# A mixer and mixture-of-experts layer on one core: an earlier branch on TensorE, rows of scale and offset by products, and the last normalization shared between three engines

## The chip, the cores and the metric

The kernel runs on one core of a Trainium2 chip. The metric is the device time of one execution in microseconds; the median of a few runs stands for it. One execution of the same program was taken by the hardware profiler, and the rows below are from it.

## The reference

One layer of an encoder, in float32, for 256 tokens of 1024 channels. All that matters here is how its two halves end and what lies between them:

```
h = HybridMixer(x)                      # attention and pooling, merged by gates, times w_out
x = layer_norm(alpha * x + h, ln1_g, ln1_b)
h = topk_moe(x, ...)                    # each token to 4 of 32 experts
x = layer_norm(alpha * x + h, ln2_g, ln2_b)

layer_norm(x, g, b) = (x - mean) * rsqrt(var + 1e-5) * g + b        # over the 1024 channels
expert e:  gu = xb @ w_gu[e] + b_gu[e]                               # 1024 -> 2048
           act = (clip(up) + 1) * gate * sigmoid(1.702 * gate)
           y = act @ w_down[e] + b_down[e]                           # 1024 -> 1024
```

Each expert has 12 MB of float32 weights (8 MB gate and up, 4 MB down), so the 32 experts have 384 MB.

## The kernel before

Tokens lie on the 128 partitions in two tiles (`t` = 0, 1), `xs[:, t, :]`. The five engines run programs of their own and meet at semaphores.

**Weights.** SyncE (SP) issues nearly all transfers, in one fixed order. `arena` is a ring of 23 places of 1 MB. While the mixer ends, single places are handed over to the experts' weights (`take_over`); after that, the loop over `ORDER[HALVES:]` waits on `half_free`, which TensorE raises when it has read a place, and issues the next load of 1, 2 or 4 places (2 up to the sixth expert, then 4, and 1 again in the last pair of experts). Behind the weights come the two rows of the last normalization, `ln2_gain` and `ln2_shift`, and then the output in four pieces.

**Experts.** They go in pairs, `pair(q)`, `q` = 0 to 14, and `last_pair()`. At most 64 tokens of an expert are taken in this first round. TensorE gathers their rows by products with a selection matrix (`gather`), multiplies by gate and up (`gate_up`), transposes the result of VectorE's `activate` (`turn_act`), multiplies by down (`down`), and adds the result back to tokens by another product (`combine`) into the four banks of `wide`. If an expert has over 64 tokens, further rounds follow, in a branch that every engine decides by `most_i`, known since the start of the experts. In TensorE's program the comparison stands between `last_pair()` and `ending()`: `If(over <= CAP)` holds `ending()`, and `Else` the further rounds and another copy of `ending()`. In this data no expert has over 64 tokens.

**The end.** The last expert's down weights come in four pieces; `last_half(h, part)` multiplies by them, the bias first, ScalarE copies each half (`ye_of`), and `last_combine(t, h)` adds it. VectorE takes the statistics of each finished bank (`last_stats`), adds epsilon to the variance (`variance`), ScalarE takes the root (`root`), and `finish(t)` on VectorE does reciprocal, (z - mean) * gain, and times 1/std plus offset, for two tiles by two halves; behind each piece SyncE issues its output.

**The first normalization.** Its scale and offset lie in `cols`, one channel per partition, for the transposed tokens of the first pair. For `xs` itself, rows repeated over all partitions are needed: `ln_b` and `ln_g`, each a broadcast load of 512 KB into free rooms, which VectorE multiplies and adds over `xs` after it has made the first experts' input. `gained` then lets `gather(1)` and `activate(0)` go on. TensorE issues three products by zeros (`keep_busy`) while VectorE chooses the second tile's experts (`chosen`), between the products of the router and those that rank the chosen tokens (`rank1_ps`).

Of the kernel before, what the change touches and what calls it, by code (L numbers as in the profile page):

```python
# [49 lines left out]
LATER = 8  # L50
HALF = 2 * D
# [100 lines left out]
def build_layer(nc, x, x_t, w_last, w_in, columns, b_v, sinks, b_gates, w_o_attn, w_pool_mix, w_o_pool, w_out, ln1_g, ln1_b,  # L152
                w_router, b_router, w_gu, biases, w_down, ln2_g, ln2_b, out):
    ctx = ExitStack()
    with ctx:
# [23 lines left out]
        unit_col = sb("unit_col", [P, 2])  # L179
# [52 lines left out]
        ending_free = number(NE - 2, 0) + ENDING + 1 - half_of(NE - 2, 0)[0] + 1  # L232
        ln2_gain, ln2_shift = room(NORM2)[:, 0:D], room(NORM2)[:, D:2 * D]
# [8 lines left out]
        ln_g, ln_b = flat[:, 1024:2048], work[:, 512:1536]  # L242
# [18 lines left out]
        sig = gate_ps[:, :]  # L261
        gate1_ps, up1_ps = wide[:, 0, :], wide[:, 1, :]
# [23 lines left out]
        ln1_in = sem("ln1_in")  # L286
# [70 lines left out]
        moe_done = sem("moe_done")  # L357
        out_done = sem("out_done")
# [42 lines left out]
        def _(sp):  # L401
# [116 lines left out]
            after("wo", "P7")  # L518
            sp.dma_start(ln_b, ln1_b[0].partition_broadcast(P)).then_inc(ln1_in, 16)
            sp.wait_ge(logits_ready, NT)  # L520
            sp.dma_start(ln_g, ln1_g[0].partition_broadcast(P)).then_inc(ln1_in, 16)
# [60 lines left out]
        def _(act):  # L582
# [184 lines left out]
        def _(pe):  # L767
# [223 lines left out]

            def gather_first(t, part):
# [92 lines left out]
            keep_busy(gate_ps, 3)  # L1085
# [112 lines left out]
            def pair(q):  # L1198
# [62 lines left out]
            def last_pair():  # L1261
# [20 lines left out]
                pe.wait_ge(spreadT_ready, q + 2)  # L1282
# [675 lines left out]
```

## Time and profile before

| | us |
|---|---|
| median of 3 runs (lowest, highest) | 1101.92 (1101.62, 1102.41) |
| the profiled execution, its own time | 1103.21 |
| its span, from first to last instruction | 1101.4 |
| TensorE busy | 1044.8 (95%) |
| VectorE busy | 318.1 (29%) |
| ScalarE busy | 102.4 (9%) |
| bytes moved | 437.84 MB, mean 398 GB/s |

The profiled execution's time is 1.8 us above its span, which is what lies around it. Busy is the time in which an engine executed; PE is TensorE, DVE is VectorE, ACT is ScalarE, SPq is SyncE's sequencer, PEld is TensorE's loading of the stationary operand. A product of two float32 operands has two records each for load and product, one in bfloat16 has one. A DMA share of 1.00 means that all 16 DMA engines moved data all the time.

### The profile page before, as it was taken

Reading aid. Unit: us, or ns where it says so; the run is one execution under the profiler, and the core shown is the slowest. Engines: PE = TensorE matmul, PEld = TensorE weight load, DVE = VectorE, ACT = ScalarE, POOL = GpSimd, SP = SyncE. Lnnn points to the kernel's source line nnn. Section 1 sums busy time; section 2 is a strip of 40 time slices with the busy share of each in tenths; the row PEclk is TensorE's granted clock in tenths of the full one; section 3 lists DMA queues with packets and bytes.
Section 4 is the critical chain, followed back from the end, with each engine's and each line's share of the span. In section 5 each row is a group of like instructions: output and inputs, shape, how many; then the busy total and the mean of one; then the engine's idle time right before and its main releaser. Section 6 shows DMA issues by size and latency. Waiting matters only on the chain.

```text
span 1101.4 us, 11089 instructions
## 1 busy us (share of the span) xinstructions
PE 1044.8 (95%) x4894; PEld 540.4 (49%) x4894; DVE 318.1 (29%) x540; ACT 102.4 (9%) x168; POOL 5.0 (0%) x17
## 2 busy tenths in 40 slices
PE   9999999999999999998989899999989898989996
PEld 7855445355555646463534355453535352636442
DVE  2898887421221212111212112121111211212023
ACT  0021111110101000000000001010101010000001
POOL 1000000000000000000000000000000000000000
PEclk9999999999999999999999999999999999999998
DMA  9934797999999999999999999999999999999994
GB/s 280 414 133 197 298 421 279 387 428 428 426 431 431 434 427 431 434 427 431 429 430 432 430 429 434 423 436 430 427 435 433 425 434 428 430 432 426 419 421 180
DMA packets 29795, 437.84 MB, mean 398 GB/s; under 512 B 3728, under 2 KB 4304, under 8 KB 6480
## 3 DMA queue, kind: packets, MB, share of 16 engines
q1 hardware_dynamic: 29344, 436.86, 94.2%
q8 instruction: 41, 0.67, 0.3%
q10 hardware_dynamic: 400, 0.23, 0.1%
q14 instruction: 10, 0.08, 0.0%
HBM read 435.80 MB, written 1.05 MB: 397 GB/s over the span
## 4 chain that ended last, share of the span: by engine, by line
PE 54%; DMA 41%; DVE 3%; SPq 1%; issue 0%; ACT 0%; DVEq 0%
DMA arena<-in_w_gu_dram 36%; PE bank L1131 22%; PE bank L885 9%; PE bank L1179 8%; PE wide L1112 5%; DMA arena<-in_w_down_dram 2%; DMA arena<-in_w_in_dram 2%; PE bank L1104 2%; PE bank L807 1%; PE wide L1131 1%; PE bank L1023 1%; PE bank L1144 1%; PE bank L1301 1%; SPq L430 1%; DVE feat L1788 0%
## 5 line engine op out<-in xcount | busy, mean ns | idle before, releaser
L1131 PE MATMUL bank<-arena,feat 128*64 128x512 f32 x1984 | 449.0, 603 | 38.7 <-DMA arena<-in_w_gu_dram 38.1
L1131 PEld LDWEIGHTS bank<-arena,feat 128*64 128x64 f32 x1984 | 207.1, 139 | 260.2 <-issue 158.7
L1768 DVE TENSOR_SCALAR work<-bank 128x512 f32<-128x512 f32 x31 | 21.4, 692 | 410.0 <-PE bank L1131 410.0
L1179 PE MATMUL bank<-arena,feat 128*64 128x512 f32 x480 | 108.9, 594 | 0.0
L1179 PE MATMUL bank<-arena,work 128*64 128x512 f32 x480 | 106.3, 595 | 2.5 <-DVE work L1782 2.5
L1788 DVE COPY feat<-bank 64x512 f32<-64x512 f32 x31 | 21.4, 689 | 246.4 <-PE bank L1165 246.4
L1179 PEld LDWEIGHTS bank<-arena,feat 128*64 128x64 f32 x480 | 62.4, 137 | 33.3
L710 ACT ACTIVATE bank<-work 128x512 f32<-128x512 f32 x31 | 18.7, 602 | 536.5 <-DVE work L1768 536.5
L1179 PEld LDWEIGHTS bank<-arena,work 128*64 128x64 f32 x480 | 33.1, 137 | 66.9 <-issue 60.0
L885 PE MATMUL bank<-arena,work 128*128 128x512 f32 x144 | 63.9, 593 | 0.0
L1104 PEld LDWEIGHTS bank<-work,xs 128*128 128x128 f32 x480 | 54.7, 192 | 9.4 <-issue 9.4
L1104 PE MATMUL bank<-work,xs 128*128 128x128 f32 x480 | 57.6, 278 | 0.0
L1112 PE MATMUL wide<-feat,work 128*128 128x512 f32 x120 | 56.0, 605 | 0.0
L807 PE MATMUL bank<-feat,arena 128*128 128x256 f32 x192 | 42.4, 381 | 1.3 <-DMA arena<-in_w_in_dram 1.2
L885 PEld LDWEIGHTS bank<-arena,work 128*128 128x128 f32 x144 | 27.0, 190 | 32.6 <-issue 32.5
L807 PEld LDWEIGHTS bank<-feat,arena 128*128 128x128 f32 x192 | 36.2, 190 | 7.0 <-DMA arena<-in_w_in_dram 2.1
L716 ACT ACTIVATE feat<-bank 64x512 f32<-64x512 f32 x31 | 18.4, 593 | 211.4 <-PE bank L1165 211.4
L1112 PEld LDWEIGHTS wide<-feat,work 128*128 128x128 f32 x120 | 21.6, 189 | 31.7 <-issue 31.7
L1023 PE MATMUL bank<-bias,sel 96*64 96x512 bf16 x124 | 34.0, 385 | 0.0
L885 PE MATMUL bank<-arena 128*128 128x512 f32 x60 | 27.6, 598 | 0.0
L1165 PE MATMUL bank<-bias,sel 96*64 96x512 bf16 x62 | 24.3, 391 | 0.0
L1770 DVE TENSOR_SCALAR work<-bank 128x512 f32<-128x512 f32 x31 | 21.4, 692 | 8.7 <-PE bank L1023 8.5
(203 smaller groups left out, 576.5 us busy)
## 6 DMA issues: line engine op xcount, KB each, us to landing
arena<-in_w_gu_dram SPq DMA_DIRECT2D x42, 4096.0 KB, 44.7
arena<-in_w_down_dram SPq DMA_DIRECT2D x21, 4096.0 KB, 46.6
arena<-in_w_gu_dram SPq DMA_DIRECT2D x40, 1024.0 KB, 24.5
arena<-in_w_gu_dram SPq DMA_DIRECT2D x18, 2048.0 KB, 18.2
arena<-in_w_down_dram SPq DMA_DIRECT2D x9, 2048.0 KB, 19.7
arena<-in_w_down_dram SPq DMA_DIRECT2D x16, 1024.0 KB, 20.8
arena<-in_w_in_dram SPq DMA_DIRECT2D x14, 1024.0 KB, 25.7
arena<-in_w_gu_dram SPq DMA_DIRECT2D x4, 3072.0 KB, 46.5
```

The costliest lines, as they stand in the source:

```text
L710: act.activation(to, gate_c, ACT.Sigmoid, scale=SW_ALPHA).then_inc(sig_ready, 1)
L807: mm = pe.matmul(ps[:, i * SEQ:(i + 1) * SEQ], weight(k, i), rhs(k), start=(k == 0), stop=(k == ks - 1))
L885: mm = pe.matmul(ps[:, :], lhs[:, k, :], w[:, k, :], start=(start and k == 0), stop=(k == n - 1), skip_group_check=True)
L1023: return pe.matmul(ps[half * CAP:(half + 1) * CAP, :], select(i, e), bias3[:, col:col + 512], start=start, stop=not start)
L1104: mm = pe.matmul((turn_ps, down_ps)[k // 4][:, (k % 4) * P:(k % 4 + 1) * P], xs[:, t, k * P:(k + 1) * P], pick[:, t, :, :], start=(t == 0) ...
L1112: return pe.matmul(wide[:, 2 * t + half, :], spreadT[:, t, half, :], ye[half], start=start, stop=stop, skip_group_check=True)
L1131: mm = pe.matmul(ps[half * CAP:(half + 1) * CAP, :], xg[:, k, i, :], w[:, col:col + 512], start=(k == 0 and j == 3), stop=(last and j < 3))
L1165: return pe.matmul(down_ps[part:part + CAP, :], select(i, e), bias3[:, 2 * D + half * 512:2 * D + (half + 1) * 512], start=start, stop=not ...
L1179: mm = pe.matmul(down_ps[part:part + CAP, :], acts[:, k % 4, k // 4, :], w[:, (k % 2) * D + half * 512:(k % 2) * D + (half + 1) * 512], st ...
L1768: dve.tensor_scalar(gate_c, gate_ps[:, :], SW_LIMIT, None, ALU.min).then_inc(gate_clamped, 1)
L1770: dve.tensor_scalar(up_c, up_ps[:, :], -SW_LIMIT, SW_LIMIT, ALU.max, ALU.min).then_inc(up_clamped, 1)
L1788: dve.tensor_copy(ye[1][part, :], down_ps[part, :]).then_inc(ye2_ready, 1)
```

## The change

1. The loads of `ln_b` and `ln_g` are gone. `rows_of(col, b)` makes such a row by eight float32 products: a column of `cols`, repeated 128 times as the stationary operand, times the identity, into two banks of `wide`. The scale's stand where the products by zeros stood; the offset's stand in the middle of the second expert's `gate_up`. VectorE multiplies `xs` by the scale before `activate(0)` and adds the offset before `activate(1)`. A new wait (`gain_used`) keeps TensorE from opening the second expert's banks before the scale is read.
2. TensorE's comparison moves from behind the last pair to behind pair 11 (`BRANCH_AT = 12`), and is turned round: `If(over > CAP)` holds the last four pairs, the further rounds and the end; `Else` holds the last four pairs and the end.
3. The biases of the last expert's down product are put first by `open_last()` ahead of the last wait in `last_pair()`; the first half's bank is `gate_ps` in place of `down_ps`.
4. Epsilon is added by the bias operand of ScalarE's root, not by an instruction of VectorE, in both normalizations.
5. The last normalization: VectorE does (z - mean) * gain for all four pieces; for three of them 1/std and the offset come from TensorE, as the product of a diagonal matrix of 1/std (made by ScalarE) with the piece, on top of the product of the identity with the offset; ScalarE copies the result out of PSUM. The fourth piece stays on VectorE. The order of the output follows.

The diff, cut to its core:

```diff
-            after("wo", "P7")
-            sp.dma_start(ln_b, ln1_b[0].partition_broadcast(P)).then_inc(ln1_in, 16)
-            sp.wait_ge(logits_ready, NT)
-            sp.dma_start(ln_g, ln1_g[0].partition_broadcast(P)).then_inc(ln1_in, 16)
...
-                for i, cut in enumerate(halves):
-                    sp.wait_ge(normed, 2 * t + i + 1)
-                    sp.dma_start(out[0, t * P:(t + 1) * P, cut], xs[:, t, cut]).then_inc(out_done, 16)
+            for signal, count, t, half in ((normed2, 1, 1, 0), (normed2, 2, 1, 1), (normed, 1, 0, 1), (normed2, 3, 0, 0)):
+                sp.wait_ge(signal, count)
+                sp.dma_start(out[0, t * P:(t + 1) * P, halves[half]], xs[:, t, halves[half]]).then_inc(out_done, 16)
...
-                act.activation(rstd[:, i % NT, :], rstd[:, i % NT, :], ACT.Sqrt).then_inc(std_ready, 1)
+                act.activation(rstd[:, i % NT, :], mv[:, i % NT, 1:2], ACT.Sqrt,
+                               bias=unit_col[:, 2:3]).then_inc(std_ready, 1)
...
-                for h, ps in enumerate((down_ps, up_ps)):
+                for h, ps in enumerate((gate_ps, up_ps)):
                     act.wait_ge(last_down, h + 1)
                     act.activation(ye_of[h], ps[:, :], ACT.Copy).then_inc(last_rows, 1)
                 root(NT)
                 root(NT + 1)
+                for t in range(NT):
+                    act.wait_ge(inverse, t + 1)
+                    act.activation(scale2[t], ident[:, :], ACT.Copy, scale=rstd[:, t, :]).then_inc(scale_set, 1)
+                for i, (t, half, ps) in enumerate(norm_ps):
+                    act.wait_ge(scaled, i + 1)
+                    act.activation(xs[:, t, halves[half]], ps[:, :], ACT.Copy).then_inc(normed2, 1)
...
+            def rows_of(col, b):
+
+                for k in range(KD):
+                    mm = pe.matmul(wide[:, b + k // 4, (k % 4) * P:(k % 4 + 1) * P],
+                                   cols[:, col + k:col + k + 1].to_broadcast([P, P]), ident[:, :], start=True, stop=True,
+                                   skip_group_check=True)
+                return mm
...
-            keep_busy(gate_ps, 3)
+            rows_of(33, 0).then_inc(gain_rows, 1)
...
+                    pe.wait_ge(gain_used, 1)
                     open_gate_up(1, n + 1, second_pieces)
-                    gate_up(1, n + 1, second, second_pieces, lambda: turn_act(n))
+
+                    def middle():
+                        turn_act(n)
+                        rows_of(41, 2).then_inc(shift_rows, 1)
+
+                    gate_up(1, n + 1, second, second_pieces, middle)
...
+                pe.wait_ge(actT_ready, NE)
+                open_last()
...
+            last_ps = (gate_ps, up_ps)
+
+            def open_last():
+
+                for h, ps in enumerate(last_ps):
                     pe.matmul(ps[0:CAP, :], select(1, NE - 1), bias3[:, 2 * D + h * 512:2 * D + (h + 1) * 512],
                               start=True, stop=False, skip_group_check=True)
+
+            def last_half(h, part):
+
+                ps = last_ps[h]
...
-            for q in range(NE // 2 - 1):
-                pair(q)
-            pe.wait_ge(flag_ready, 1)
-            over = pe.value_load(most_i[0:1, 0:1], min_val=0, max_val=SEQ)
-            last_pair()
+            def closing():
+
+                for q in range(BRANCH_AT, NE // 2 - 1):
+                    pair(q)
+                last_pair()
...
-                pe.wait_ge(actT_ready, NE)
...
+                pe.wait_ge(ln2_in, 2 * 16)
+                for _, half, ps in norm_ps:
+                    pe.matmul(ps[:, :], ident[:, :], ln2_shift[:, halves[half]],
+                              start=True, stop=False, skip_group_check=True)
+                for i, (t, half, ps) in enumerate(norm_ps):
+                    pe.wait_ge(scale_set, t + 1)
+                    pe.wait_ge(centred, i + 1)
+                    pe.matmul(ps[:, :], scale2[t], xs[:, t, halves[half]], start=False, stop=True,
+                              skip_group_check=True).then_inc(scaled, 1)
+
+            for q in range(BRANCH_AT):
+                pair(q)
+            pe.wait_ge(flag_ready, 1)
+            over = pe.value_load(most_i[0:1, 0:1], min_val=0, max_val=SEQ)
+            with pe.If(over > CAP):
+                closing()
...
+                open_last()
+                ending()
+            with pe.Else():
+                closing()
                 ending()
...
-                dve.tensor_scalar(rstd[:, t, :], mv[:, t, 1:2], EPS, None, ALU.add).then_inc(var_ready, 1)
+                dve.sem_inc(var_ready, 1)
...
-            dve.wait_ge(ln1_in, 2 * 16)
-            for t in range(NT):
-                then(dve.tensor_tensor(xs[:, t, :], xs[:, t, :], ln_g, ALU.mult))
-                ins = dve.tensor_tensor(xs[:, t, :], xs[:, t, :], ln_b, ALU.add)
-                if t == 0:
-                    then(ins)
-            ins.then_inc(gained, 1)
+            def row_step(t, b, op):
+
+                return dve.tensor_tensor(xs[:, t, :], xs[:, t, :],
+                                         wide[:, b:b + 2, :].rearrange("p b n -> p (b n)"), op)
+
+            dve.wait_ge(gain_rows, 1)
+            then(row_step(0, 0, ALU.mult))
+            then(row_step(1, 0, ALU.mult))
+            dve.sem_inc(gain_used, 1)
...
+                        dve.wait_ge(shift_rows, 1)
+                        then(row_step(0, 2, ALU.add))
+                        then(row_step(1, 2, ALU.add))
+                        dve.sem_inc(gained, 1)
...
-            dve.wait_ge(gained, 1)
...
-            def finish(t):
-                invert(NT + t)
-                for half, cut in enumerate(halves):
-                    then(dve.scalar_tensor_tensor(out=xs[:, t, cut], in0=wide[:, 2 * t + half, :], scalar=mv[:, t, 0:1],
-                                                  in1=ln2_gain[:, cut], op0=ALU.subtract, op1=ALU.mult))
-                    dve.scalar_tensor_tensor(out=xs[:, t, cut], in0=xs[:, t, cut], scalar=rstd[:, t, :],
-                                             in1=ln2_shift[:, cut], op0=ALU.mult, op1=ALU.add).then_inc(normed, 1)
+            def centre(t, half):
+
+                return dve.scalar_tensor_tensor(out=xs[:, t, halves[half]], in0=wide[:, 2 * t + half, :],
+                                                scalar=mv[:, t, 0:1], in1=ln2_gain[:, halves[half]],
+                                                op0=ALU.subtract, op1=ALU.mult)
...
-                finish(t)
+                invert(NT + t)
+                dve.sem_inc(inverse, 1)
+            for t, half, _ in norm_ps:
+                centre(t, half).then_inc(centred, 1)
+            then(centre(0, 1))
+            dve.scalar_tensor_tensor(out=xs[:, 0, halves[1]], in0=xs[:, 0, halves[1]], scalar=rstd[:, 0, :],
+                                     in1=ln2_shift[:, halves[1]], op0=ALU.mult, op1=ALU.add).then_inc(normed, 1)
```

## Rows read from the trace of the kernel before

**Rows 1.** Engines and DMA by stretch; columns as the answer names them, the last DMA's GB/s.
```profile
200.00:300.00 100.00, 99.66 (x500) 49.54 (x498) 29.67 (x68) 8.37 (x14) 0.00 (x0) 1.00 1.01 426
...
500.00:600.00 100.00, 92.32 (x424) 40.43 (x422) 15.64 (x34) 5.38 (x9) 0.00 (x0) 0.98 1.00 430
...
1000.00:1101.00 101.00, 88.45 (x411) 43.60 (x407) 23.54 (x44) 8.86 (x15) 0.00 (x0) 0.97 0.86 357
```

**Rows 2.** Waits of TensorE for transfers, 840 to 1030 us.
```profile
PE bank L1131 <- DMA arena<-in_w_gu_dram: 13.9, 7, 2.5
```

**Rows 3.** Issues of SyncE behind the weights of the mixer, in order of time.
```profile
189.24 0.33 SPq L521 DMA_DIRECT2D feat<-in_ln_g_dram  x1
...
195.30 0.33 SPq L469 DMA_DIRECT2D arena<-in_w_down_dram  x1
```

**Rows 4.** Engines and DMA in half microseconds.
```profile
195.50:196.00 0.50, 0.50 (x6) 0.24 (x4) 0.00 (x0) 0.47 (x3) 0.00 (x0) 1.00 0.11 41
...
196.00:196.50 0.50, 0.50 (x6) 0.24 (x4) 0.00 (x0) 0.50 (x1) 0.00 (x0) 1.00 0.91 147
```

**Rows 5.** The chain that ended last, 189 to 199 us: start, duration, what.
```profile
189.21 0.97 PE bank L996 x8
...
190.19 0.65 PE bank L771 x3
...
191.54 1.17 PE bank L996 x8
...
192.73 0.47 ACT feat L696
...
193.34 5.37 PE bank L1131 x24
```

**Rows 6.** The gathers of all pairs, from the costliest groups of the page.
```profile
L1104 PE MATMUL bank<-work,xs 128*128 128x128 f32 x480 | 57.6, 278 | 0.0
```

**Rows 7.** Two weight loads of SyncE, and the first one's time to landing.
```profile
L469 SPq DMA_DIRECT2D arena<-in_w_gu_dram x1: 328/328/328, 221.8 to 221.8; - x1
...
arena<-in_w_gu_dram SPq DMA_DIRECT2D x1, 2048.0 KB, 14.7
...
L469 SPq DMA_DIRECT2D arena<-in_w_gu_dram x1: 332/332/332, 229.5 to 229.5; - x1
```

**Rows 8.** TensorE, in order of time, where the thirteenth pair begins.
```profile
858.39 7.09 PE L1131 MATMUL bank<-arena,feat 128*64 128x512 f32 x32 [1.65 <-DMA arena<-in_w_gu_dram]
```

**Rows 9.** TensorE's last step, behind its jump over the other branch.
```profile
L155 PEldq DRAIN  x1: 68/68/68, 1093.2 to 1093.2; - x1
```

**Rows 10.** The mixer's products in the chain, 61 to 89 us.
```profile
61.48 27.70 PE bank L885 x64
```

**Rows 11.** The chain that ended last, 1079 to 1099 us.
```profile
1079.97 0.33 PE bank L1295
...
1092.90 0.76 DVE xs L1870
...
1094.44 0.67 DVE xs L1870
...
1098.24 0.75 DVE xs L1872
```

**Rows 12.** The end in order of time: products, copy, reciprocal, issues of the output.
```profile
1085.60 1.13 PE L1309 MATMUL wide<-arena 128*128 128x512 f32 x2
...
1088.53 2.84 PE L1309 MATMUL wide<-arena 128*128 128x512 f32 x6
...
1088.64 0.60 ACT L750 ACTIVATE arena<-bank 128x512 f32<-128x512 f32 x1 [4.25 <-PE bank L1301]
...
1092.71 0.16 DVE L1648 RECIPROCAL rstd<-rstd 128x1 f32<-128x1 f32 x1
...
1094.47 4.88 SPq L545 DMA_DIRECT2D out_dram<-xs  x4
```

**Rows 13.** A stretch of the end, columns as in the first group, the clock before the last two.
```profile
1094.00:1096.00 2.00, 0.00 (x0) 0.00 (x0) 1.93 (x4) 0.00 (x0) 0.00 (x0) 0.85 0.33 124
```

More of the change, by code:

```diff
@@ L50 @@
 LATER = 8
+BRANCH_AT = 12
 HALF = 2 * D
@@ L149, in landings, with build_layer @@
     return at
-def build_layer(nc, x, x_t, w_last, w_in, columns, b_v, sinks, b_gates, w_o_attn, w_pool_mix, w_o_pool, w_out, ln1_g, ln1_b,
+def build_layer(nc, x, x_t, w_last, w_in, columns, b_v, sinks, b_gates, w_o_attn, w_pool_mix, w_o_pool, w_out,
                 w_router, b_router, w_gu, biases, w_down, ln2_g, ln2_b, out):
@@ L178, in build_layer @@
         br_row = sb("br_row", [P, NE])
-        unit_col = sb("unit_col", [P, 2])
+        unit_col = sb("unit_col", [P, 3])
         wsum = sb("wsum", [P, 2, NE])
@@ L232, in build_layer @@
         ending_free = number(NE - 2, 0) + ENDING + 1 - half_of(NE - 2, 0)[0] + 1
+        scale2 = [work[:, t * P:(t + 1) * P] for t in range(NT)]
         ln2_gain, ln2_shift = room(NORM2)[:, 0:D], room(NORM2)[:, D:2 * D]
@@ L241, in build_layer @@
         up_c = work[:, 512:1024]
-        ln_g, ln_b = flat[:, 1024:2048], work[:, 512:1536]
         spreadT = work[:, 1024:1536].rearrange("p (t h q) -> p t h q", t=NT, h=2)
@@ L261, in build_layer @@
         sig = gate_ps[:, :]
+        norm_ps = ((1, 0, turn_ps), (1, 1, down_ps), (0, 0, gate_ps))
         gate1_ps, up1_ps = wide[:, 0, :], wide[:, 1, :]
@@ L285, in build_layer @@
         normed = sem("normed")
-        ln1_in = sem("ln1_in")
+        gain_rows = sem("gain_rows")
+        gain_used = sem("gain_used")
+        shift_rows = sem("shift_rows")
         ln2_in = sem("ln2_in")
@@ L357, in build_layer @@
         moe_done = sem("moe_done")
+        centred = sem("centred")
+        inverse = sem("inverse")
+        scale_set = sem("scale_set")
+        scaled = sem("scaled")
+        normed2 = sem("normed2")
         out_done = sem("out_done")
@@ L1289, in last_pair @@
                                   start=False, stop=False, skip_group_check=True)
-            def last_half(h, part):
-                ps = (down_ps, up_ps)[h]
-                if part == 0:
+            last_ps = (gate_ps, up_ps)
+            def open_last():
+                for h, ps in enumerate(last_ps):
                     pe.matmul(ps[0:CAP, :], select(1, NE - 1), bias3[:, 2 * D + h * 512:2 * D + (h + 1) * 512],
                               start=True, stop=False, skip_group_check=True)
+            def last_half(h, part):
+                ps = last_ps[h]
                 w, got, count, freed = ring_spot(NE - 1)(KD + 2 * h + part)
@@ L1329, in ending @@
                     last_combine(t, 1)
-            with pe.If(over <= CAP):
-                ending()
-            with pe.Else():
+                pe.wait_ge(ln2_in, 2 * 16)
[13 more added lines that the diff above has]
+                closing()
                 pe.sem_inc(down_done, 1)
@@ L1513, in _ @@
             done[0] += 1
+            dve.memset(unit_col[:, 2:3], EPS).then_inc(dve_step, 1)
+            done[0] += 1
             dve.wait_ge(router_in, 2 * 16)
@@ L1748, in _ @@
                                   cols[:, 33 + k:34 + k], cols[:, 41 + k:42 + k], ALU.mult, ALU.add).then_inc(xg_high, 1)
-            dve.wait_ge(ln1_in, 2 * 16)
-            for t in range(NT):
-                then(dve.tensor_tensor(xs[:, t, :], xs[:, t, :], ln_g, ALU.mult))
-                ins = dve.tensor_tensor(xs[:, t, :], xs[:, t, :], ln_b, ALU.add)
-                if t == 0:
-                    then(ins)
-            ins.then_inc(gained, 1)
+            def row_step(t, b, op):
[5 more added lines that the diff above has]
+            dve.sem_inc(gain_used, 1)
             def pick_pair(q):
@@ L1882, in _ @@
             for t in range(NT):
-                finish(t)
-INS = ["x", "x_t", "w_last", "w_in", "columns", "b_v", "sinks", "b_gates", "w_o_attn", "w_pool_mix", "w_o_pool", "w_out", "ln1_g", "ln1_b",
+                invert(NT + t)
[5 more added lines that the diff above has]
+                                     in1=ln2_shift[:, halves[1]], op0=ALU.mult, op1=ALU.add).then_inc(normed, 1)
+INS = ["x", "x_t", "w_last", "w_in", "columns", "b_v", "sinks", "b_gates", "w_o_attn", "w_pool_mix", "w_o_pool", "w_out",
        "w_router", "b_router", "w_gu", "biases", "w_down", "ln2_g", "ln2_b"]
```

## The prediction

> **What bounds the kernel now.** I read the table of stretches first. From 200 us on, the DMA engines are busy all the time at 426 to 430 GB/s, with TensorE at 99.7% in 200 to 300 us and only at 92% in 500 to 600 us [rows 1]. The table of waits says why: TensorE waits for weights, 13.9 us in seven waits between 840 and 1030 us [rows 2]. A pair of experts is 24 places of the ring, 25.17 million bytes, and at 430 GB/s takes the transfers 58.5 us; TensorE, busy 92.3 of 100 us in that stage, needs 54 us of it at most. So it gains on the transfers from 200 us on until it has used up what had landed, and from there on the stream of weights sets the pace. The stream's end is set by two things alone: when it started without a break, and how many bytes it has. TensorE's work in between is free as long as places of the ring are freed before the stream runs dry.
>
> When did it start? The issues of SyncE and the half microseconds show it. The second row load is issued at 189.24 us, and the next transfer, the first that waits for the experts' own reading of the ring, at 195.30 us [rows 3]. Between 195.5 and 196.0 us the DMA engines are almost idle (share 0.11, 41 GB/s), and then they start again [rows 4]. So everything issued earlier, both row loads too, is over by 196 us. The start of the unbroken stream is TensorE's first freed place, 195.3 us, and that hangs on a chain of TensorE and VectorE without slack: gather, products by zeros (L771), ranks, gather, ScalarE's copy, first gate and up product at 193.34 us [rows 5].
>
> **Rows by products, the scale's.** They stand where L771 stood, on that chain. The costliest groups have the same kind of product (128x128 stationary, 128 columns, float32): 15 gathers of 16 products in 480 records [rows 6], so a product is two passes. Eight passes take 0.97 us in the chain where they run unhindered, and 1.17 us where they wait [rows 5]. Eight products are 16 passes: 1.95 us (2.3 at most) against the 0.65 us of L771 [rows 5]. The ranks come 1.3 us later, and all behind them: +1.3 us (bounds +1.1 and +1.7). Queued behind it on TensorE are the ranks, the second gather and the first expert; VectorE's choice, ScalarE's copy and SyncE's first load wait for those. Epsilon in ScalarE's root takes an instruction out of the first normalization, but the tokens' second tile waits there for TensorE's router products: 0, at best -0.15.
>
> **The row loads.** They are 1.05 MB, which is 2.4 us of a full stream. They were through before the idle half microsecond [rows 4], and the stream behind it starts at TensorE's signal. I take 0; -2.4 us is the other bound.
>
> **The offset's rows and VectorE's steps.** 1.95 us of TensorE in the middle of the second expert. The places freed behind it come 1.95 us later to a stream that is by then fed ahead: the load issued at 221.8 us took 14.7 us to land, at 236.5 us, and the next one was issued at 229.5 us [rows 7], 7 us earlier. A load needs some 3 us from issue to its first bytes and its landing beyond the transfer itself, at most (the lone one of 195.3 us moved bytes at 196.0 us [rows 3, 4]); 4 us of cover are left, 2 after the delay. Cost 0 with that cover, +1.95 us without. VectorE has the same elements to pass as before, now from PSUM, 2.6 us for two tiles and one row (an estimate from 0.67 us for 512 columns [rows 11]). Behind the offset's rows TensorE has half an expert to do, 32 passes, 7 us at the rate of 24 in 5.37 us [rows 5], before `activate(1)` can start; and the scale is multiplied while the first expert's later passes run, so that the new wait for it (`gain_used`), with the second expert queued behind it, ends before TensorE comes to it. Both 0.
>
> **The comparison.** Before, it is passed without a jump into `ending()`: the chain has the bias at 1079.97 us as TensorE's own work and no wait ahead of it [rows 11]; 0 is gained there, at best 0.3. Now it is a jump over four pairs and the further rounds. What such a jump costs is seen once: TensorE's last product ends at 1088.53 + 2.84 = 1091.37 us [rows 12], and its last step behind the jump over `Else` comes at 1093.2 us [rows 9]: 1.8 us, and 2.8 us if the sequencer, which runs ahead of the array, was free a microsecond earlier. The place is 856.7 us, and TensorE waits there 1.65 us for weights anyway [rows 8]; 12 us of further waits follow [rows 2]. Queued behind the jump are TensorE's own products alone, and in that stage most of the ring's 23 MB are on order, since TensorE waits for them, so the stream does not run dry for it. Cost 0; 2.8 us without the cover. The Trainium skill has a rule against this part: a taken branch whose target lies outside the small instruction buffer forces a fetch by DMA before the engine goes on (Runtime: NRT & Kernel Launch, Instruction fetch mechanics). By that rule alone the jump costs a stall; the gap at the end of the trace agrees [rows 9]. The sum is the same with it, since the waits take it in.
>
> **The last expert's biases.** The first of them stands with 0.33 us in the chain [rows 11], the second inside the products of L1301. Ahead of `last_pair()`'s last wait they run while TensorE waits for VectorE's copy of rows. I take -0.33 for the first and -0.2 for the second, -0.5 us (bounds -0.3 and -0.7). From there on the chain goes by TensorE's products and not by a transfer; that the last four pieces of weights have landed half a microsecond ahead of their use is taken from that.
>
> **The last normalization.** Before, from the first (z - mean) at 1092.90 us to the end of the last step at 1098.24 + 0.75 = 1098.99 us [rows 11], and the fourth output is issued at 1094.47 + 4.88 - 0.33 = 1099.02 us [rows 12]. New, on the same clock: epsilon's 0.15 us is saved once, the second reciprocal (0.16 us [rows 12]) now stands before the first step and waits for the second root: start 1093.07. Steps without a wait between them come every 0.67 us [rows 11]. VectorE: three pieces done at 1093.82, 1094.49 and 1095.16, the fourth with its second step at 1096.6. TensorE: 64 passes of 512 columns took 27.70 us [rows 10], 0.43 each. After its last combine (array free at 1091.2) the identity times offset are 6 passes, to 1093.8; then per piece 0.87 us, with 1.13 us from its start to its result [rows 12]: 1095.0, 1095.85, 1096.7. ScalarE's copy adds 0.60 us [rows 12]: the third piece is ready at 1097.3 us and is the last to be issued. ScalarE's diagonal matrices are done by 1093.5. That is -1.7 us; the last two outputs now leave 0.6 us apart instead of 1.5, so I take off 0.1: -1.6 us (bounds -2.2, if TensorE is in time for VectorE's pace, and -0.6).
>
> **Sum.** +1.3 + 0 + 0 + 0 - 0.5 - 1.6 = -0.8 us. The profiled span goes from 1101.4 to 1100.6, its own time from 1103.2 to 1102.4. The median of the runs was 1.3 us below the profiled execution's time: 1101.1 us. A measurement of this kernel can tell some 0.2%, 2.2 us; so this is no change that can be told.
>
> **Rivals.**
> *Bytes count.* If the stream is one long queue from before 190 us on, the row loads' 2.4 us come off the end and the delay of 1.3 us at its start is hidden: -2.4 - 0.5 - 1.6 = -4.5 us, 1097.4. For it: DMA shares near 1 in 188 to 195 us. Against it: the idle half microsecond [rows 4]. 12 in 100.
> *The offset's rows starve the stream.* If the stream has under 2 us in hand at 229.5 us, the 1.95 us come to the end as well: -0.8 + 1.95 = +1.1 us, 1103.0, slower than before. It decides from the point where the earlier load lands less than some 5 us after the next issue; the rows show 7 [rows 7]. 10 in 100.
> *The jump is not covered.* If it takes far longer than seen at the end, because its fetch has to pass the full DMA queues, more than the 14 us of waits behind it: the rest would come to the end. With the 2.8 us of an uncovered jump the time is 1103.9. By the Trainium skill's rule (Runtime: NRT & Kernel Launch, Instruction fetch mechanics), there is a fetch at each such jump; the trace agrees as far as one gap can [rows 9]. 6 in 100.
> *The ending gives back.* TensorE's clock is still full until 1094 us and falls in 1094 to 1096 us, mean 0.85 [rows 13], after it has stood idle since 1091.4 us. Now it works until 1093.8 and again from 1094. If it were at its lower level, 1.2 GHz, for the three pieces, each of the six passes costs 0.43 us more, up to 2.6 us: 1103.7. Against it: the gap is far shorter than the one before the fall. 7 in 100.
>
> **How the numbers follow.** The sum as it stands has the other 65 in 100, with its own range 1099.9 to 1102.4 (bounds of the terms: front 0.6 of width, biases 0.4, ending 1.6). For 8 in 10, the range reaches to the starving stream and part of the way to the rival of the bytes: 1099.2 to 1103.0. Faster by over 0.2%, below 1099.7: the 12 of the bytes and 10 of the sum, where the front costs less and the ending gives its full 2.2. Slower by over 0.2%, above 1104.1: 6, a part of the last three rivals. The rest, 72, within.
>
> **What would show each step.** In the changed kernel's profile: 16 passes before the ranks, about 1.95 us, and the first gate and up product 1.3 us later; no DMA in the 2 us ahead of the first ring load at about 196.6 us, and full shares behind it; 16 passes at about 218 us with the DMA share still 1.00 in 225 to 245; a gap of TensorE of 2 to 4 us at about 857 us in place of the wait for weights; the first products of the last half directly behind the combine; the last output issued 4.2 us after the first (z - mean), where it was 6.1. It would be wrong if the stream had a second start behind 200 us, or if the products' rows came cheaper than 16 passes.

## The result

| | before | changed |
|---|---|---|
| median of 20 runs, us | 1102.45 (1101.14 to 1104.34) | 1103.59 (1102.37 to 1108.52) |
| ratio to before | 1 | 1.0013 (1.0007 to 1.0019) |
| span of the profiled execution, us | 1101.4 | 1101.8 |

The change costs 1.4 us by the ratio (0.8 to 2.1; 1.1 us by the two medians alone) where the forecast was a gain of 0.8 us. That is inside the 0.2% called "no change", but 20 runs tell it from nothing, it lies on the other side, and the median stands above the range of 1099.2 to 1103.0. Before's median, too, is 0.5 us higher over 20 runs than over the three that the forecast started from. Two slow executions are left out of the ratios below: one of 1140 us of the kernel before, beside experiments 5 to 8, and one of 2199 us in experiment 7.

**The front.** The chain that ended last, of the changed kernel (start, duration, what); L1015 is the gather, L1006 the eight row products, L1150 gate and up:

```profile
187.81 0.97 PE bank L1015 x8
188.78 1.79 PE wide L1006 x16
...
191.27 1.17 PE bank L1015 x8
...
193.07 5.37 PE bank L1150 x24
...
216.15 1.79 PE wide L1006 x16
```

From the gather's eight passes to the first gate and up product it was 193.34 - 189.21 = 4.13 us [rows 5] and is 193.07 - 187.81 = 5.26 us: +1.13 us, in place of the 1.3 forecast, since 16 passes take 1.79 us and not 1.95. (That 193.07 is still earlier than before's 193.34 is the mixer's doing: over all 18 traces this gather starts anywhere from 187.0 to 190.5 us, though nearly nothing ahead of it was changed. So I compare distances between marks, not times of day.) The DMA engines, in stretches (columns as in rows 1), of the changed kernel:

```profile
192.00:194.00 2.00, 1.36 (x10) 0.69 (x11) 0.00 (x0) 1.51 (x5) 0.00 (x0) 1.00 0.00 0
...
206.00:216.00 10.00, 10.00 (x53) 3.56 (x50) 6.63 (x24) 0.60 (x1) 0.00 (x0) 1.00 1.02 437
216.00:226.00 10.00, 10.00 (x59) 4.96 (x58) 4.52 (x5) 0.60 (x1) 0.00 (x0) 1.00 1.01 431
226.00:236.00 10.00, 10.00 (x61) 7.03 (x59) 1.38 (x2) 1.19 (x2) 0.00 (x0) 1.00 1.00 423
236.00:246.00 10.00, 9.83 (x52) 4.11 (x52) 2.34 (x6) 1.78 (x3) 0.00 (x0) 1.00 1.01 427
```

With the row loads gone, the 2 us ahead of the stream are empty (0 GB/s), so the bytes saved did not bring its start forward. Behind it the stream is full over the offset's products: over 206 to 246 us it moves 17.18 MB, and 17.13 to 17.23 in the twelve kernels that keep the row loads.

**The jump.** TensorE in order of time, and the stretches behind it:

```profile
859.24 0.23 PEld L1150 LDWEIGHTS bank<-arena,feat 128*64 128x64 f32 x4 [3.52 <-issue]
859.27 7.07 PE L1150 MATMUL bank<-arena,feat 128*64 128x512 f32 x24 [3.06 <-DMA arena<-in_w_gu_dram]
```

```profile
861.00:863.00 2.00, 2.00 (x7) 0.66 (x5) 0.00 (x0) 0.00 (x0) 0.00 (x0) 0.51 1.03 434
863.00:865.00 2.00, 2.00 (x12) 0.84 (x10) 0.00 (x0) 0.00 (x0) 0.00 (x0) 1.00 1.02 434
```

The gap is 3.06 us where 1.65 us stood before [rows 8] (2.8 to 3.8 us in all seven kernels with the early comparison); behind it the clock is at its lower level (0.51) from 859.5 to 863 us, which the forecast had not priced. The DMA share does not fall. But the delay is not wholly gone at the end. The mark there is the product behind VectorE's last copy of rows, "the last pair's mark" from here on; before:

```profile
1077.98 1.99 PE wide L1288 x8
```

and, changed, 1078.48 us (the first line of the next chain). From the first gate and up product that is 884.64 us before and 885.41 us changed, 0.77 us longer. In the seven kernels with the early comparison this distance is 885.2 to 886.0 us, mean 885.6; in the ten others, without experiment 4, it is 884.4 to 885.5 us, mean 884.8. Nearly all of the difference arises in the last pair of experts: from the copy of rows before the last to the last pass 44.7 us on average (44.3 to 45.5), against 44.1 (43.6 to 44.3).

**The end.** The chain, and the instructions in order of time:

```profile
1078.48 1.99 PE wide L1315 x8
1080.47 5.30 PE bank L1333 x24
```

```profile
1088.62 2.84 PE L1341 MATMUL wide<-arena 128*128 128x512 f32 x6
...
1091.30 2.74 PE L1364 MATMUL bank<-arena,ident 128*128 128x512 f32 x6
...
1093.95 2.73 DVE L1924 SCALAR_TENSOR_TENSOR xs<-wide,mv,arena 128x512 f32<-128x512 f32 x4 [0.16 <-DVE rstd L1698]
1094.85 2.81 PE L1369 MATMUL bank<-xs,work 128*128 128x512 f32 x6 [0.81 <-DVE xs L1924]
...
1096.61 2.19 SPq L549 DMA_DIRECT2D out_dram<-xs  x4
...
1097.70 0.60 ACT L763 ACTIVATE xs<-bank 128x512 f32<-128x512 f32 x1 [0.26 <-PE bank L1369]
```

The products follow the combine directly, where the bias stood between them [rows 11]. The last combine ends at 1091.46 us (1091.37 before [rows 12]). The first (z - mean) starts 2.49 us behind it, where it was 1.53; the issues of the outputs end 7.34 us behind it, where it was 7.98 (1094.47 + 4.88 [rows 12]); and the span ends 10.34 us behind it, where it was 10.03. So the outputs leave 0.6 us earlier and end 0.3 us later. The output's own rows show where that goes; issue to landing, the kernel before, then the changed one:

```profile
DMA to landing us min/median/max: 2.0/2.0/2.2
```

```profile
DMA to landing us min/median/max: 2.0/2.6/3.1
```

### The profile page after: what moved, and what is told of

It is laid out like the page before. It is cut to its first block, busy times and chain, and to the rows that moved or that the text cites. A ratio compares the mean times of both kernels' runs of the same rounds, so it can differ in the third digit from the quotient of the medians.

```text
span 1101.8 us, 11178 instructions
## 1 busy us (share of the span) xinstructions
PE 1051.1 (95%) x4935; PEld 545.6 (50%) x4935; DVE 315.4 (29%) x534; ACT 105.2 (10%) x173; POOL 5.0 (0%) x17
## 4 chain that ended last, share of the span: by engine, by line
PE 57%; DMA 39%; DVE 2%; issue 0%; ACT 0%; SPq 0%; DVEq 0%
DMA arena<-in_w_gu_dram 36%; PE bank L1150 23%; PE bank L896 9%; PE bank L1198 8%; PE wide L1131 5%; PE bank L818 4%; DMA arena<-in_w_down_dram 2%; PE bank L1123 2%; PE wide L1150 1%; PE bank L1042 1%; PE bank L1333 1%; DMA arena<-in_w_in_dram 1%; PE bank L1163 1%; DVE feat L1840 0%; DVE work L1834 0%
## 5 line engine op out<-in xcount | busy, mean ns | idle before, releaser
L1150 PE MATMUL bank<-arena,feat 128*64 128x512 f32 x1984 | 448.0, 601 | 37.9 <-DMA arena<-in_w_gu_dram 37.3
L1150 PEld LDWEIGHTS bank<-arena,feat 128*64 128x64 f32 x1984 | 207.0, 138 | 258.1 <-issue 158.2
L1820 DVE TENSOR_SCALAR work<-bank 128x512 f32<-128x512 f32 x31 | 21.4, 692 | 410.1 <-PE bank L1150 410.1
L1163 PEld LDWEIGHTS bank<-ident,work 128*128 128x128 f32 x128 | 14.6, 141 | 18.9 <-issue 18.9
```

Source lines behind the costliest of these rows:

```text
L1150: mm = pe.matmul(ps[half * CAP:(half + 1) * CAP, :], xg[:, k, i, :], w[:, col:col + 512], start=(k == 0 and j == 3), stop=(last and j < 3))
L1163: mm = pe.transpose(turn_ps[:, f * P:(f + 1) * P], up_c[:, f * P:(f + 1) * P], ident[:, :])
L1820: dve.tensor_scalar(gate_c, gate_ps[:, :], SW_LIMIT, None, ALU.min).then_inc(gate_clamped, 1)
```

## The experiments

Each was compared with the kernel before on its chip. "From combine to end" is the distance from the end of the last combine to the span's end in its profile, 10.03 us before.

**1. The rows alone.** Part 1 of the change on the kernel before, all of its diff that speaks of `rows_of`, `row_step` and the two loads.

> The kernel before with the rows by products alone (comparison, biases, epsilon and ending as before). Theory A, the scale's products delay the start of the weight stream one for one: +1.1 us against before, the first gate and up product 1.1 to 1.3 us later behind the second router products, no DMA work for some 4 us ahead of the first ring load, the offset's products free. Rival B, the offset's products starve the stream as well: +1.5 to +3.0 us. Rival C, bytes count: -1 us or less.

1.0008 (0.9999 to 1.0017), +0.9 us. From the gather to gate and up 193.14 - 187.88 = 5.26 us, 1.13 more than before, and from combine to end 10.14. The interval (-0.1 to +1.9 us) allows A and the lower end of B, and C is out. The stretches do not show B: the stream moves 17.17 MB over 206 to 246 us, against 17.23 before.

**2. The ending alone.** Parts 3 to 5 of the change on the kernel before: `open_last()`, the root's bias operand, and the three pieces over TensorE and ScalarE.

> The kernel before with the ending alone (shared normalization, biases first, epsilon in the root; rows and comparison as before). Theory A, the ending gives back all it saves, by waits of VectorE ahead of its first step and by four outputs leaving at once: 0 us, between -0.5 and +0.5, the last output issued about 0.6 us earlier behind the last combine and landing about 3 us behind its issue. Rival B, the profile of the change was a bad execution and the ending gives what was forecast: -2.1 us.

1.0004 (0.9995 to 1.0012), +0.4 us. A holds and B is out: the forecast gain is not there. In this execution the end came 12.08 us behind the combine, later than A's account has it, and no output landed as fast as before's:

```profile
DMA to landing us min/median/max: 2.7/3.0/4.6
```

**3. The comparison alone.** `BRANCH_AT` and `closing()` on the kernel before.

> The kernel before with the comparison behind pair 11 alone. Theory A, covered by the wait for weights that stands there anyway: 0 us (-0.3 to +0.3), a gap of TensorE of about 3.5 us at 856 us, followed by a stretch at the lower clock. Rival D, the fetches of the jump disturb the stream or leave the end later: +0.5 us or more.

1.0004 (0.9995 to 1.0012): not to be told from nothing, nor from D's 0.5 us. From combine to end 10.09. The gap is 3.83 us, and from the first gate and up product to the last pair's mark there are 886.0 us, the longest but one of all.

**4. The scale's rows behind the first expert.** On the first experiment, the diff cut to its core:

```diff
-            rows_of(33, 0).then_inc(gain_rows, 1)
+            keep_busy(gate_ps, 3)
...
+                    rows_of(33, 2).then_inc(gain_rows, 1)
                     open_gate_up(1, n + 1, second_pieces)
```

> As the first, but the three products by zeros are back in their place, and the scale's products stand behind the first expert's gate and up product, in banks 2 and 3 of `wide`, with VectorE's multiplication behind activate(0); the offset's products wait for that. Theory A: the stream starts as before, 0 us against before and 1.1 us less than the first. Rival B, products behind the stream's start cost too: +1.5 us or more. Rival C: -2 us.

1.0020 (1.0012 to 1.0029), +2.2 us. A failed, B holds. Two of its stretches:

```profile
216.00:226.00 10.00, 10.00 (x56) 5.39 (x54) 6.08 (x17) 0.00 (x0) 0.00 (x0) 1.00 0.95 385
...
236.00:246.00 10.00, 9.83 (x51) 4.69 (x49) 1.39 (x2) 1.19 (x2) 0.00 (x0) 1.00 1.00 404
```

Over 206 to 246 us it moves 0.84 MB less than the changed kernel (429, 385, 416 and 404 against 437, 431, 423 and 427 GB/s, ten us each), 2.0 us of a full stream. From the first gate and up product to the last pair's mark there are 886.05 us, 1.4 more than before. So the cover ahead of the second expert is under 2 us. On the same chip the first experiment took 1103.44 us and this one 1105.29: the place is worse than on the chain.

**5. Outputs held.** On the kernel before:

```diff
-                    sp.wait_ge(normed, 2 * t + i + 1)
+                    sp.wait_ge(normed, 2 * NT)
                     sp.dma_start(out[0, t * P:(t + 1) * P, cut], xs[:, t, cut]).then_inc(out_done, 16)
```

> The kernel before, but SyncE holds back all four outputs until the last piece is ready, and then issues them in a row. Theory A, four outputs at once cost beyond their issues: the last issue comes 1.0 us later and lands 2.6 to 4 us after it instead of 2.0, together +1.6 to +3.0 us. Rival, an output lands 2.0 us after its issue whatever goes before it: +1.0 us.

1.0021 (1.0012 to 1.0030), +2.3 us; from combine to end 12.10, +2.07. A holds in the total. The last issue ends 1.49 us later behind the combine than before (9.47 against 7.98), more than the 1.0 expected, as the issues take 0.43 us in a row in place of 0.34; the rest of the span behind it is 0.58 us longer (2.63 against 2.05). Landing 2.0/2.5/2.7 us.

**6. Two pieces and two.** The ending of the change with tile 0 over TensorE and ScalarE, tile 1 on VectorE; the comparison where it was before. The diff against the second experiment, cut to its core:

```diff
-        norm_ps = ((1, 0, turn_ps), (1, 1, down_ps), (0, 0, gate_ps))
+        norm_ps = ((0, 0, turn_ps), (0, 1, down_ps))
```

> The kernel before with the ending of the change, but two pieces and two: tile 0's two pieces over TensorE and ScalarE, tile 1's two wholly on VectorE, outputs in the order in which they come, spread over some 2 us. Theory A: the first output leaves 0.4 to 0.8 us earlier than in the change's ending and the last lands 0.5 to 1 us earlier against its last combine: -0.5 us against before (-1.2 to 0). Rival, the end is a matter of the last step alone, not of the spacing: +0.3 us, as in the run of the ending alone.

1.0006 (0.9995 to 1.0017), inconclusive: the runs spread from 1100.5 to 1107.0 us. From combine to end 9.86 in the profile, whose execution was one of the shorter ones (1100.56 us). It doesn't settle it.

**7. The scale's products twice.** On the first experiment:

```diff
             gather_first(0, 1)
+            rows_of(33, 0)
             rows_of(33, 0).then_inc(gain_rows, 1)
```

> The kernel with the rows by products alone, and the scale's eight products ahead of the ranks made twice. Theory A, every microsecond there comes to the end: 1.9 us more than with them once, +2.8 us against before. Rival, the stream has something in hand at its start: +1.5 us or less. In the trace, the time from the last quarter of the first gather to the first gate and up product grows by 1.9 us.

1.0021 (1.0012 to 1.0030), +2.3 us, 1.4 us more than once by the ratios, whose intervals overlap, and 1.8 by the medians, which are from two chips. The chain:

```profile
187.90 0.97 PE bank L1001 x8
188.88 3.57 PE wide L992 x32
...
194.95 5.33 PE bank L1137 x23
```

7.05 us from gather to gate and up, 1.79 more than once, and the distance from there to the last pair's mark is no shorter for it (885.16 us, and 884.94 once). A holds, by the trace: that place has no slack.

**8. The offset's products twice.** On the first experiment:

```diff
                         turn_act(n)
+                        rows_of(41, 2)
                         rows_of(41, 2).then_inc(shift_rows, 1)
```

> The kernel with the rows by products alone, and the offset's eight products in the middle of the second expert made twice (3.8 us in place of 1.9). Theory A, as forecast, with cover left behind the first 1.9 us: 0 to +0.5 us more than once, +1.1 us against before, DMA full at 425 GB/s from 205 to 250 us. Rival B, the stream is starved there: 1.9 us more, +2.8 us against before, and stretches of DMA below 400 GB/s between 215 and 240 us.

1.0019 (1.0009 to 1.0030), +2.1 us, 1.2 us more than once with intervals that overlap. The stretches of 206 to 246 us move 434, 428, 415 and 422 GB/s, 0.19 MB or 0.4 us less than the changed kernel. That lies between the theories, but it is not shown to come to the end: the profiled execution (1102.55 us) is one of the two shortest of its eleven, and its distance to the last pair's mark, 884.4 us, is the shortest of all. 1.8 us are covered; about 3.6 us the runs only suggest a loss.

**9. The change without its rows.** Parts 2 to 5 on the kernel before.

> The change without its first part: the two row loads and the products by zeros are back, comparison and ending as changed. Theory A, the rows cost 1.1 us at the stream's start and the ending gives next to nothing: +0.2 us against before (-0.5 to +0.8), about 1.1 us less than the change; no instruction fetch of TensorE among the outputs, since its jump is 240 us earlier, and so no straggling output packets. Rival, the rows are free and the ending or the comparison costs all of it: +1.3 us, as the change.

0.9995 (0.9986 to 1.0004), -0.6 us, against +1.4 us with them, so the rival is out. The difference of 2.0 us is more than the 1.1 expected, but both intervals leave room for it. The first (z - mean) starts 2.13 us behind the combine, the issues of the outputs end 6.98 us behind it, a full 1.0 us earlier than before, and the span ends 3.04 us behind the last issue in place of 2.05. From combine to end 10.02: the shared normalization gives nothing.

**10. Two pieces and two, comparison behind pair 11.** The sixth with part 2 of the change.

> Row loads as before, comparison behind pair 11, biases first, and the ending in two and two pieces. Theory A: the outputs are spread and no fetch meets them; from the last combine to the end 9.3 us (10.0 before), with the biases' 0.4 us: -1.0 us against before (-1.6 to -0.3), the fastest of all. Rival, as the two-and-two run showed: +0.6 us.

0.9988 (0.9979 to 0.9997), -1.3 us; from combine to end 9.35. Faster than both kernels.

**11. The biases alone.** Part 3 on the kernel before: `open_last()` and `last_ps = (gate_ps, up_ps)`.

> The kernel before with the biases of the last down product ahead of the wait alone. Theory A: 0.4 us shorter from the copy of rows to the last combine, all of it kept: -0.4 us. Rival: the last pieces of weights are late for it, 0.

0.9994 (0.9985 to 1.0003), -0.7 us by the runs, which excludes neither theory. The traces are sharper: from the copy of rows to the end of the last combine 14.23 us before and 13.82 in all nine kernels that have the early biases, to 0.01 us. -0.41 us, and from the combine to the end 10.06 in this kernel: kept.

**12. The scale's products spread.** On the first experiment:

```diff
-            rows_of(33, 0).then_inc(gain_rows, 1)
+            rows_of(33, 0, range(0, 2))
...
             gather_first(1, 0)
+            rows_of(33, 0, range(2, 4))
...
+                    if e == 0 and k == 6:
+                        rows_of(33, 0, range(4, 8)).then_inc(gain_rows, 1)
```

> The kernel with the rows by products alone, the scale's eight products spread: two where the products by zeros stood, two in TensorE's wait for ScalarE's first copy, four behind the sixth step of the first expert's gate and up. Theory A: first gate and up product as before to 0.1 us, the stream starts as before: +0.1 us against before (-0.3 to +0.6), 0.8 us less than the rows in one place. Rival B, products behind the stream's start starve it: +1 us or more.

1.0020 (1.0011 to 1.0029), +2.2 us. The chain is as short as before (188.51 to 192.43, 3.92 us), and yet it is slower. Of its stretches,

```profile
206.00:216.00 10.00, 9.46 (x49) 5.52 (x51) 8.26 (x24) 0.60 (x1) 0.00 (x0) 1.00 0.99 413
216.00:226.00 10.00, 10.00 (x58) 4.70 (x55) 4.19 (x8) 0.00 (x0) 0.00 (x0) 1.00 0.99 418
```

and 419 and 417 GB/s behind them: 0.51 MB less than the changed kernel, 1.2 us. Besides, TensorE stands idle for half a microsecond in 206 to 216 us (9.46 of 10). By the runs A failed and B holds: even 0.9 us inside the first expert is not covered. The missing bytes are the likely cause, but not a shown one: the profiled execution is the fastest of its eleven (1102.59 us), and from its gather to its end pass 912.4 us, 0.2 more than before.

**13 and 14. Small outputs.** Each output writes the first 128 of its 512 channels, in the old ending and in the changed one (without rows); the rest of the output is left out. The old ending's:

```diff
-                    sp.dma_start(out[0, t * P:(t + 1) * P, cut], xs[:, t, cut]).then_inc(out_done, 16)
+                    sp.dma_start(out[0, t * P:(t + 1) * P, i * 512:i * 512 + 128], xs[:, t, i * 512:i * 512 + 128]).then_inc(out_done, 16)
```

> The kernel before, but each of the four outputs writes only the first 128 of its 512 channels; the rest of the output is left out. Theory A: its outputs lie 1.5 us apart and don't meet, only the last one's transfer gets shorter, by some 0.4 us: -0.4 us against before.

> The change without the rows by products (row loads as before), with the same small outputs as the one before it (128 of 512 channels of each piece, the rest left out). Theory A, the ending lost its gain to 1 MB of outputs in a row: landing 2.0 us or less behind the last issue, from the last combine to the end 8.6 us (10.0 before), -1.8 us against before and 1.4 us less than the small outputs in the old ending. Rival, a fixed wait in the new ending: no more than 0.5 us less than the small outputs in the old ending.

Old ending: 1.0003 (0.9994 to 1.0011), from combine to end 9.63. Changed ending: 0.9986 (0.9976 to 0.9996), 8.95. Landing, changed ending:

```profile
DMA to landing us min/median/max: 1.6/1.8/2.0
```

With full outputs the two endings are equal (10.03 and 10.02); with a quarter of the bytes the changed one is 0.68 us shorter in the traces, 1.1 with the biases, and 1.9 us shorter by the runs. The traces give two thirds of what A expected from combine to end (9.63 - 8.6), and more than the rival's 0.5. In the changed ending the outputs are issued as early as in experiment 9 (6.93 and 6.98 us behind the combine), and the span ends 2.02 us behind the last issue in place of 3.04: the 1.0 us of late landing goes with the bytes. The old ending's -0.4 us stands in the trace alone, as the runs say +0.3 (-0.7 to +1.2).

**15 and 16. Tile 0 first.** VectorE does tile 0's two pieces ahead of tile 1's last statistics. In 15 ScalarE still had the second root ahead of the diagonal matrix; 16 turns those two round. The diff of 15 against the tenth, cut to its core:

```diff
-            last_stats(1, 1)
-            variance(1)
             dve.wait_ge(ln2_in, 2 * 16)
+            centre(0, 0).then_inc(centred, 1)
             invert(NT)
             dve.sem_inc(inverse, 1)
-            for t, half, _ in norm_ps:
-                centre(t, half).then_inc(centred, 1)
+            centre(0, 1).then_inc(centred, 1)
+            last_stats(1, 1)
+            variance(1)
```

> As the two-and-two ending with the comparison behind pair 11, but VectorE does tile 0's two (z - mean) * gain ahead of tile 1's last statistics, and tile 1's first one while ScalarE takes the second root. Theory A: the first output leaves about 1 us earlier, the last issue 0.3 us earlier, 9.0 us from the last combine to the end (9.35 with two and two): -1.5 us against before (-2.2 to -0.8). Rival, the last step alone counts and VectorE's work is the same: -1.2 us, as the two-and-two ending.

0.9996 (0.9987 to 1.0005), -0.4 us; from combine to end 11.41 where 9.0 and 9.35 were expected (the runs alone exclude neither theory). In the trace both failed by a wait of my own making: TensorE stood idle for 1.9 us until 1093.85 us, waiting for the diagonal matrix behind the second root, and its clock fell:

```profile
1094.00:1096.00 2.00, 2.00 (x3) 0.82 (x4) 1.90 (x5) 0.24 (x1) 0.00 (x0) 0.52 0.00 0
```

> The ending with tile 0 first, with ScalarE's diagonal matrix for tile 0 ahead of its second root. Theory A: TensorE's first normalizing product starts 2 us earlier than in the run it mends, at full clock, outputs start 2 us earlier; from the last combine to the end 9.0 us (11.4 there, 9.35 with two and two): -1.5 us against before (-2.3 to -0.7). Rival, outputs cost the same wherever they start: as the two-and-two ending, -1.2 us.

0.9987 (0.9978 to 0.9996), -1.4 us; from combine to end 9.06, as expected. Its gain on the tenth (0.3 us in the traces) is not to be told by the runs.

## Why the forecast was wrong

**The step that failed** is the last normalization, -1.6 us with bounds of -2.2 and -0.6. It measures +0.31 us in the changed kernel's trace and -0.01 in the same ending without the rows (experiment 9). The forecast was -1.7 for the last issue and +0.1 for the landing; experiment 9 measures -1.0 and +1.0, the changed kernel -0.64 and +0.95. Both parts were off:

- *The landing of the outputs.* I took 0.1 us for four outputs close together. It is 1.0 us: the span ended 2.05 us behind the last issue before (1101.40 - 1099.35) and 3.0 us now. Before, the outputs lay 1.5 us apart, a piece's 0.6 us of transfer far inside that. Now 1 MB is ready within 2 us, and the stretch of the changed kernel around the last issues is nearly full of it, so the transfer itself has become the end:

```profile
1098.00:1100.00 2.00, 0.00 (x0) 0.00 (x0) 0.00 (x0) 0.30 (x1) 0.00 (x0) 1.00 0.93 341
```

  Experiments 13 and 14 show it by taking the bytes away. Experiment 5 has the same without any of the change, but only 0.58 of its 2.07 us are landing.
- *VectorE's way to the first (z - mean).* I had it 0.17 us later. It is 0.6 us later in experiment 9 (2.13 us behind the combine against 1.53) and 0.96 in the changed kernel, of which 0.4 is a gap of VectorE ahead of a statistics instruction that the same ending did not show in other profiles. The rest is in small steps: the root with its bias operand takes 0.29 us in place of 0.20, and the increments of a semaphore that stand alone in VectorE's program: in the changed kernel's chain some 0.1 us pass behind each before the next instruction. Four such were added; I had counted instructions that compute only. In experiment 9 another 0.3 us are lost between that first step and the last issue: TensorE's first product starts 0.90 us behind it and not 0.75, and the last issue ends 0.50 us behind its copy, where it was 0.36 behind VectorE's last step.

**The front** was right in mechanism and 0.17 us too dear: +1.13 against +1.3. Experiment 7's trace has it one for one. **The row loads** at 0: the stream starts at TensorE's signal behind an idle stretch. The rival of the bytes fell. **The offset's rows** at 0: right for what stands there, as the stream misses 0.05 MB, 0.1 us, over 206 to 246 us, no more than kernels differ that leave the front alone. But the cover is not shown to be the 2 us that were to be left: with one more round of them (8) the stream misses 0.19 MB, and just ahead of the second expert (4) and inside the first (12) the runs are 2.2 us slower. The forecast read the reserve at 229.5 us and not nearer to the stream's start, where 4 and 12 are thinnest (385 GB/s in 216 to 226 us, 413 in 206 to 216 us). **The comparison** at 0 is not confirmed: the traces show some 0.7 us in the last pair in all seven kernels that have it. The forecast had priced the gap and not the lower clock behind it. The runs cannot tell: +0.4 us (-0.6 to +1.3) for it alone, and experiments 9, 10 and 16, which have it, are not slower than before. Why a delay at 856 us should show only in the last pair is open. **The biases**: -0.41 against -0.5.

The marks of the traces add up to +1.13 + 0.77 - 0.41 + 0.31 = +1.8 us from the gather to the end; the runs say +1.4 (0.8 to 2.1). Forecast were -0.8. Of the 2.6 us between the sums 1.9 lie in the ending and 0.77 between the first gate and up product and the last pair's mark. The rival that the ending gives its gain back was right in the outcome and wrong in the cause: the clock that it named stays at 1.00 to 1100 us, behind a gap of 0.81 us. In experiment 15 it fell behind a gap of 1.9 us. One slip stands in the forecast's own range: the bounds of its terms reach from -1.8 to +0.8 us, 1100.1 to 1102.7, so that "below 1099.7" was not within the sum's reach.

**Open.** Whether TensorE's jump at the end, when it falls among the outputs, costs anything: the second experiment has it there (an instruction fetch between 1098 and 1099 us, then single output packets up to 1101 us, 12.08 us to the end), the ninth does not (10.02), with 1.0 us between their ratios and intervals that overlap. The sixth has a fetch where its last output ends (9.86 us to the end), the tenth, with the same ending, has none (9.35). It would explain why the sixth was inconclusive and the tenth clear, but it was not tried by itself.

## What to carry to other kernels

Taking work off the engine that ends last moves the end only to whatever comes next: price the last transfers as a block, bytes over bandwidth from the moment the first piece is ready, and not as one fixed time behind the last issue. Where a stream of weights sets the pace, the one place whose every microsecond counts is the chain that frees its first place, and right behind it the stream has little in hand; here bytes moved ahead of it were free, and so was one round of products a full expert later. Count instructions that only signal, too, and with a stall of TensorE the lower clock behind it. A profile is one execution: ask where its own time lies among the runs before a difference of the medians is read from it.

## What the runs showed of the hardware

- Four outputs of 256 KB issued in a row take 0.43 us each to issue, against 0.34 when they lie apart, and land up to 2.7 us after the issue, against 2.0 to 2.2 (experiment 5). With 64 KB each and apart, 1.6 us (experiment 14).
- A jump of TensorE to a far place showed as a gap of 3.1 us (2.8 to 3.8 in seven kernels) in a stage where the DMA engines were full, followed by some 3.5 us at the lower clock. The Trainium skill (Runtime: NRT & Kernel Launch, Instruction fetch mechanics) says that a branch out of the fetched window has to wait for a fetch by DMA; the trace agrees. Of the changed kernel's DMA queues (packets, MB, share of 16 engines' time) the one that carries instructions, in 855 to 860 us, where the kernel before has no packet of it:

```profile
q8 instruction: 1, 0.02, 1.3%
```
